# Attention heads turned and multiplied apart from the retention heads, masks made early, extraction columns placed between products

### What does this kernel compute?

```python
o_mla = latent_attention(q, k, v, k_c, v_c)               # 8 heads of 64: 512 columns
y_f = retention_chunkwise(q, k, v, log_gamma[0], state_f, False)
y_b = flip(retention_chunkwise(flip(q), flip(k), flip(v), log_gamma[1], state_b, True))
y = head_groupnorm(y_f + y_b, g_ret)                      # 4 heads of 128: 512 columns
o_ret = jax.nn.silu(gate) * y
o = jnp.concatenate([o_mla, o_ret], axis=-1) @ w_out[l]   # 256 x 1024 @ 1024 x 1024
x_new = x + gt1 * o
...
mod = jax.nn.silu(c) @ w_ada[l] + b_ada[l]
sh1, sc1, gt1, sh2, sc2, gt2 = jnp.split(mod[:, None, :], 6, axis=-1)
h = modulate(rmsnorm(x_new, g_norm2[l]), sh2, sc2)
```

### What does the change do?

The attention heads' half of `o` is transposed before retention's products, the retention half after the first unit of `w_out`; the products accumulate in banks 4 to 7. The decay masks are computed during the input projections; `diff` stays in the constants, and two attention tiles lie in buffer 0 of `wh` and `wl`, so unit 14 is split after the head norms. The retention output lies by head pairs in banks 2 and 3 and is normalised pair by pair. The causal attention of the second stack is treated alike. Groups 2, 5 and 9 are extracted whole before the transposes. The columns of groups 1, 3, 6, 7 and 8 are multiplied in between the products of a weight unit, and a gate (groups 1 and 8) after that unit.

```diff
-_spread(7, range(94, 102))
-_spread(8, [104, 105, 109, 110, 111, 112, 113, 114])
+_spread(7, range(95, 103))
+_spread(8, [105, 106, 109, 110, 111, 112, 113, 114])
 _spread(9, [118, 119, 120, 121, 122, 123, 124, 127])
-EXTRACT_AFTER = {7: 1, 103: 7}
+EXTRACT_AFTER = {7: 1, 104: 7}
...
+            pe.wait_ge(o_ready, NT)
+            turn_heads_half(N_RET, o, 0)
             pe.wait_ge(rt_evac, 6)
...
-            turn(N_RET, o)
             for j in range(3):
-                acc_product(W_OUT + j, hh, hl, 2 * j, j == 0, False, 8 * N_RET)
+                if j == 1:
+                    turn_heads_half(N_RET, o, 1)
+                acc_product(W_OUT + j, hh, hl, 2 * j, j == 0, False, 8 * N_RET, None, HEADS_BANK)
...
+            take(2)
+            take(3)
+
+            dve.wait_ge(in_const, 16)
+            dve.wait_ge(lg_exp, 1)
...
+            for h in range(RH):
+
+                link(nc.vector.tensor_scalar(mask[:, h, 0:2, :], diff, lg[:, 1, 4 + h:5 + h], None, ALU.mult))
...
+            take(4)
...
+            decay(0)
+            decay(1)
             evac_low(N_RET, hl, hh, (0, 1))
+            decay(2)
+            head_stats(0)
+            decay(3)
+            head_norms(0)
+            head_stats(1)
+            head_norms(1)
+            take(14)
+            evac_low(N_RET, hl, hh, (2,))
...
-            def extract_and_turn(g, n, x_base):
-
-                extract_columns(g)
-                turn(n, xn, (0,))
-                pe.wait_ge(x_ready, x_base + 3)
-                extract_gate(g)
-                turn(n, xn, (1,))
+            def extract_then_turn(g, n):
+
+                extract(g)
                 pe.wait_ge(ex_taken, EX_BASE[g] + 1)
+                turn(n, xn)
+                pe.wait_ge(ex_taken, EX_BASE[g + 1])
...
+            def column_products(g, j0, j1):
+
+                c0, c1 = EX_COLS[GROUPS[g][0]]
+                for j in range(j0, min(j1, c1 - c0)):
+                    c = c0 + j
+                    ins = nc.tensor.matmul(ps[:, EX_BANKS[g][0], j:j + 1], acc[:, c * P:(c + 1) * P], ones[:, 0:1],
+                                           start=True, stop=True, skip_group_check=True)
+                    if c == c1 - 1:
+                        ins.then_inc(ex_done, 1)
...
                     if u + h == 6:
                         pe.wait_ge(in_const, 16)
                         pe.wait_ge(evac, 14)
-                        extract(1)
-                    rows_product(u + h, tiles, [ps[:, b, :] for b in banks], 512, 4 * h, 4, h == 0, h == 1)
+                    rows_product(u + h, tiles, [ps[:, b, :] for b in banks], 512, 4 * h, 4, h == 0, h == 1, None,
+                                 1 if u + h == 6 else None)
+                    if u + h == 6:
+                        extract_gate(1)
...
-                                 8 * N_MIX2)
+                                 8 * N_MIX2, 8 if (b, h) == (1, 0) else None)
+                    if (b, h) == (1, 0):
+                        extract_gate(8)
...
             queries_gates(0)
-            extract(8)
...
+                if h == 12:
+                    pe.wait_ge(fo_gated, NT)
+                    turn_heads_half(N_FOX, o_f, 0)
             fox_values(FH - 1)
-            turn(N_FOX, o_f)
             for j in range(3):
-                acc_product(WO + j, hh, hl, 2 * j, j == 0, False, 8 * N_FOX)
+                if j == 1:
+                    turn_heads_half(N_FOX, o_f, 1)
+                acc_product(WO + j, hh, hl, 2 * j, j == 0, False, 8 * N_FOX, None, HEADS_BANK)
```

More of the change, by code:

```diff
@@ L167 @@
 WHOLE = (R_C, R_RET, R_LN, R_KH, R_QH)
-RT_N = [1 if r in WHOLE else 2 for r in range(17)]
+RT_N = [1 if r in WHOLE and r != R_RET else 2 for r in range(17)]
+MS_STEP = {R_C: 1, R_RET: 2, R_LN: 4, R_KH: 5, R_QH: 6}
 RT_BASE = [sum(RT_N[:r]) for r in range(len(RT_N) + 1)]
@@ L278, in build @@
         rkt = in_r("rkt", 4, [P, RH, 2 * TOK])
[L279 to L282, removed]
+        mask = in_r("mask", 16, [P, RH, 4, TOK])
+        mt = gate[:, 1, :].rearrange("p (j k t) -> p j k t", j=2, k=NT)
+        pr = in_r("pr", 40, [P, 2, 4, TOK])
         gh = in_r("gh", 0, [P, NFF, TOK], F32R)
@@ L700, in evac_low, with residual @@
                                                 ALU.subtract).then_inc(t_lo, 1)
-            def residual(t, parts, slot, r, ready):
+            def residual(t, parts, slot, r, ready, bank):
                 for i, cc in enumerate(parts):
@@ L716, in residual, with both_rows @@
                     nc.vector.tensor_tensor(x[:, t, cc], x[:, t, cc], xn[:, t, cc], ALU.add).then_inc(x_ready, 1)
-            def both_rows(place, last_unit, slot, r, x_base):
-                residual(0, whole, slot, r, ((acc_done, 2 * place + 1),))
-                residual(1, halves, slot, r, ((acc_done, 2 * place + 2), (w_used, split_no(last_unit) + 1)))
+            def both_rows(place, last_unit, slot, r, x_base, bank=0):
+                residual(0, whole, slot, r, ((acc_done, 2 * place + 1),), bank)
+                residual(1, halves, slot, r, ((acc_done, 2 * place + 2), (w_used, split_no(last_unit) + 1)), bank)
                 dve.wait_ge(x_ready, x_base + 3)
@@ L777, in _ @@
             evac_low(N_X, hl, hh, range(4))
-            for u in range(2, 5):
-                take(u)
+            take(2)
+            take(3)
+            dve.wait_ge(in_const, 16)
+            dve.wait_ge(lg_exp, 1)
+            nc.vector.tensor_scalar(lg[:, 0, :], lg[:, 1, :], -1.0, None, ALU.mult)
+            link(nc.vector.tensor_scalar(lg[:, 2, :], lg[:, 1, :], -float(TOK), None, ALU.mult))
+            for h in range(RH):
+                link(nc.vector.tensor_scalar(mask[:, h, 0:2, :], diff, lg[:, 1, 4 + h:5 + h], None, ALU.mult))
+                nc.vector.scalar_tensor_tensor(mask[:, h, 0:2, :], diff, lg[:, 0, h:h + 1], mask[:, h, 0:2, :],
+                                               ALU.mult, ALU.min).then_inc(arg_ready, 1)
+            take(4)
             dve.wait_ge(sq_done, SQ_BASE[R_C + 1])
@@ L820, in _ @@
             take(W_UQ)
-            take(14)
             for t in range(4):
@@ L856, in _, with decay @@
                                         ps[:, t, :].rearrange("p (h c) -> p h c", h=MLA_H),
[L857 to L869, removed]
+                                        bcast(prec[:, t:16:2], 2, MLA_V), ALU.mult).then_inc(o_ready, 1)
+            def decay(h):
                 dve.wait_ge(mask_ready, h + 1)
@@ L896, in _, with places, head_stats @@
-            evac_low(N_RET, hl, hh, (0, 1))
+            def places(g):
+                return [(4 * g + 2 * t + i, t, 2 * g + i, ps[:, 2 + g, t * TOK + i * RDK:t * TOK + (i + 1) * RDK])
+                        for t in range(NT) for i in range(2)]
+            def head_stats(g):
+                dve.wait_ge(y_done, 2 * g + 2)
+                c = R_AT[R_RET] + 4 * g
+                for j, _, _, y in places(g):
+                    ins = nc.vector.bn_stats(bns[:, j, :], y)
+                link(ins)
+                for j, _, _, _ in places(g):
+                    ins = nc.vector.bn_aggr(bna[:, j, :], bns[:, j, :])
+                link(ins)
+                nc.vector.tensor_scalar(ms[:, c:c + 4], bna[:, 4 * g:4 * g + 4, 1], EPS, None, ALU.add)\
+                    .then_inc(ms_ready, 1)
@@ new lines, in head_norms @@
+            def head_norms(g):
+                c = R_AT[R_RET] + 4 * g
+                dve.wait_ge(rt_ready, RT_BASE[R_RET] + g + 1)
+                link(nc.vector.reciprocal(rs[:, c:c + 4], rt[:, c:c + 4]))
+                for t in range(NT):
+                    for j, t_, h, y in places(g):
+                        if t_ == t:
+                            ins = nc.vector.tensor_scalar(o[:, t, HALF + h * RDK:HALF + (h + 1) * RDK], y,
+                                                          bna[:, j, 0:1], rs_of(R_RET, j), ALU.subtract, ALU.mult)
+                    link(ins)
+                    cc = slice(2 * g * RDK, (2 * g + 2) * RDK)
+                    to = o[:, t, HALF + cc.start:HALF + cc.stop]
+                    ins = nc.vector.tensor_tensor(to, to, rg[:, t, cc], ALU.mult)
+                    if g == 1:
+                        ins.then_inc(xn_ready, 1)
@@ L906, in next_rows @@
                 normalise(r, 0, whole)
+                if group is not None:
+                    extract_gate(group)
                 normalise(r, 1, halves)
@@ L910, in next_rows @@
                 evac_low(n, hl, hh, (2, 3))
-                if group is not None:
-                    extract_gate(group)
-            both_rows(0, W_OUT + 3, 0, None, X_FF0)
+            both_rows(0, W_OUT + 3, 0, None, X_FF0, HEADS_BANK)
             next_rows(R_FF0, N_FF0, 2, 18)
@@ L1212, in squares, with root @@
                     nc.scalar.activation(sqj[:, 0:n], src, ACT.Square, accum_out=ss[:, c:c + 1]).then_inc(sq_done, 1)
-            def root(r):
-                c0, c1 = R_AT[r], R_AT[r + 1]
-                act.wait_ge(ms_ready, WHOLE.index(r) + 1)
```

(93 more changed lines are left out.)

138 lines of the change are left out of this document (63 added, 75 removed).

### What did one profiled run look like?

One profiled execution on the slowest core, in us unless ns is written; L12 is line 12 of the kernel. 1 busy time (PEld: TensorE's weight loads), 2 busy tenths in 40 slices (PEclk: granted clock), 3 DMA queues, 4 the chain that ended last, 5 costly groups with the idle time before them and its releaser, 6 DMA issues.

```text
span 1269.5 us, 18181 instructions
## 1 busy us (share of the span) xinstructions
PE 1165.3 (92%) x7032; PEld 1005.6 (79%) x7032; DVE 835.5 (66%) x867; ACT 594.9 (47%) x858; POOL 244.1 (19%) x169
## 2 busy tenths in 40 slices
PE   5899898889999998979979999998988898999997
PEld 1677567669999776879869998886766786999986
DVE  3784755577896968786765675857958757444434
ACT  4642555346655346434464443336435546444433
POOL 1004501004666301010002232200202000223300
PEclk9999999889999998989989998998998998999999
DMA  9784720037876986956437876974948303565550
GB/s 334 284 326 176 272 100 10 25 108 240 293 244 232 351 296 202 329 184 238 162 113 259 300 274 229 346 254 141 327 158 298 133 1 104 166 195 178 187 198 34
DMA packets 124383, 263.43 MB, mean 208 GB/s; under 512 B 8313, under 2 KB 76481, under 8 KB 114081
## 3 DMA queue, kind: packets, MB, share of 16 engines
q1 hardware_dynamic: 121553, 254.29, 57.2%
q0 software_dynamic: 2768, 8.28, 2.2%
HBM read 261.50 MB, written 1.05 MB: 207 GB/s over the span
## 4 chain that ended last, share of the span: by engine, by line
PE 70%; DVE 15%; issue 6%; ACT 5%; DMA 3%; SPq 1%; POOL 0%; DVEq 0%; ACTq 0%; POOLq 0%
PE ps L1670 20%; PE ps L1671 19%; PE ps L1672 19%; DVE wl L567 3%; DVE acc L579 2%; ACT wh L1193 2%; DMA raw<-in_w_in_dram 2%; PE ps L1695 1%; DVE x L716 1%; PE ps L1928 1%; PE ps L1752 1%; PE ps L1944 1%; PE ps L1769 1%; PE ps L1914 1%; DVE xn L714 1%
## 5 line engine op out<-in xcount | busy, mean ns | idle before, releaser
L567 DVE TENSOR_TENSOR wl<-raw,wh 128x2048 fp32r<-128x2048 f32 (+1 forms) x154 | 352.9, 2292 | 278.2 <-ACT wh L1193 278.0
L1193 ACT ACTIVATE wh<-raw 128x2048 fp32r<-128x2048 f32 (+1 forms) x154 | 291.8, 1895 | 369.1 <-PE ps L1672 368.6
L1670 PE MATMUL ps<-hh,wh 128*128 128x256 f32 (+1 forms) x1192 | 342.1, 287 | 17.4 <-DVE hl L699 9.3
L1671 PE MATMUL ps<-hl,wh 128*128 128x256 f32 (+1 forms) x1192 | 340.0, 285 | 0.0
L1672 PE MATMUL ps<-hh,wl 128*128 128x256 f32 (+1 forms) x1192 | 340.0, 285 | 0.0
L1670 PEld LDWEIGHTS ps<-hh,wh 128*128 128x128 f32 (+1 forms) x1192 | 229.7, 193 | 21.0 <-DVE hl L699 6.9
L1671 PEld LDWEIGHTS ps<-hl,wh 128*128 128x128 f32 (+1 forms) x1192 | 229.3, 192 | 0.2
L1672 PEld LDWEIGHTS ps<-hh,wl 128*128 128x128 f32 (+1 forms) x1192 | 229.2, 192 | 0.2
L2369 POOL TENSOR_TENSOR gl<-hid,gh 128x256 f32 (+1 forms) x66 | 101.8, 1542 | 318.8 <-ACT gh L1513 318.8
L579 DVE SCALAR_TENSOR_TENSOR acc<-au,cs,acc 128x2048 f32<-128x2048 f32 x56 | 139.1, 2484 | 20.5 <-DMA acc<-in_ada_b_dram 15.2
L1670 PE MATMUL ps<-wh,hh 128*128 128x512 f32 (+1 forms) x352 | 140.4, 399 | 13.2 <-DVE wl L567 4.7
(11 more groups left out here) (316 smaller groups left out, 1472.5 us busy)
## 6 DMA issues: line engine op xcount, KB each, us to landing
au<-in_ada_w_dram SPq DMA_DIRECT2D x48, 1024.0 KB, 7.1
raw<-in_ffn_w_gu_dram SPq DMA_DIRECT2D x88, 512.0 KB, 4.7
raw<-in_w_up_dram SPq DMA_DIRECT2D x44, 512.0 KB, 4.8
raw<-in_ffn_w_down_dram SPq DMA_DIRECT2D x44, 512.0 KB, 4.5
au<-in_w_ada_dram SPq DMA_DIRECT2D x18, 1024.0 KB, 6.3
raw<-in_a_w_in_dram SPq DMA_DIRECT2D x32, 512.0 KB, 4.9
raw<-in_w_down_dram SPq DMA_DIRECT2D x22, 512.0 KB, 4.7
raw<-in_w_in_dram SPq DMA_DIRECT2D x16, 512.0 KB, 5.5
```

The source lines that it names most:

```text
L567: nc.vector.tensor_tensor(wl[:, s % 2, 0:n], raw[:, u % RAW, 0:n], wh[:, s % 2, 0:n].bitcast(F32), ALU.subtract).then_inc(lo_done, 1)
L1193: nc.scalar.activation(wh[:, s % 2, 0:n], raw[:, u % RAW, 0:n], ACT.Copy).then_inc(hi_done, 1)
L1670: nc.tensor.matmul(to, lh, rh, start=start, stop=False, skip_group_check=True)
L1671: nc.tensor.matmul(to, lh, rl, start=False, stop=False, skip_group_check=True)
```

### How long did it take before?

| | before |
|---|---|
| time, median of 3 runs | 1265.69 us (1265.44 to 1265.77) |
| the profiled execution | 1271.29 us, span 1269.5 us |
| mean granted TensorE clock | 0.959 |
| TensorE / VectorE / ScalarE / GpSimd busy | 92% / 66% / 47% / 19% |
| share of the chain that ended last: TensorE / VectorE | 70% / 15% |
| granted clock, 215 to 229 us (retention) | 0.88 |
| granted clock, 229 to 240 us (head norms, transposes) | 0.72 |
| granted clock, 1030 to 1036 us (end of the causal attention) | 0.72 |
| gate extraction between the two turns, three places | 3.25, 3.07 and 3.41 us |
| extraction of 16 columns, two places | 3.46 and 3.47 us |

### What did the forecast say?

TensorE, 92% busy, was taken as the bound, so only its stalls and the half clock after them count. 5 + 7 + 2.5 + 7.5 − 5 − 1.5 = 15.5 us saved gave 1250 us, 8 in 10 between 1240 and 1260.

### Did it help?

New time over old: 0.9892, so faster.

| | before | after |
|---|---|---|
| time, median | 1265.57 us (1263.96 to 1265.77, 4 runs) | 1248.45 us (1247.36 to 1250.33, 4 runs) |
| ratio after to before | | 0.9892, 95% interval 0.9866 to 0.9917 |
| the profiled execution | 1271.29 us, span 1269.5 us | 1250.33 us, span 1248.5 us |
| TensorE busy, rest of the span | 1165.3 us, 104.2 us | 1154.1 us, 94.4 us |

The kernel is 17.1 us faster. Where a range further down reaches 1266.46 or 1272.25 us, its highest execution is one of a slower kind that any kernel shows at times; the median given with the range counts it, the ratio does not.

The account below looks back on a forecast made before the run.

Parts of the forecast that it names:

- columns between products save nothing: Columns multiplied between a weight unit's products: no time saved, because their weight loads remain.
- retention: From attention's end to the first output product: early masks save 5 us, output products hiding the second norm 7 us.
- gates: Gate broadcast products at three places between transposes, moved beside the residual's VectorE work: about 2.5 us each, 7.5 us saved.
- group 8: Accumulator cleared some 5.5 us later, and TensorE's wait for VectorE with it: 5 us lost.
- causal attention: Step after the causal attention, 2.4 us of transposes and about 4 us around them: 2.5 us saved.
- projections: The early extraction ending one product later, and mask work moved among the projections: 1.5 us lost together.
- The counter-case: Masks starve projections of weight halves, late clearing idles TensorE into half clock: some 20 us, about 1270 us; slower 0.05.

Follow-up runs that it names:

- five variants: Changed kernel with heads turned together, masks late, both, gates between turns, or group 8 first: 1248.85, 1246.50, 1248.47, 1245.50, 1238.64 us.
- second trace of the changed kernel: The changed kernel profiled again with no edit, on the chip of three of the variants: 1249.26 us, ratio to before 0.9849.

### Why was the prediction right, and where it was not?

The forecast was 15.5 us saved, 1250 us; measured were 17.1 us, 1248.45 us. The direction, the range and the largest terms held. One step failed outright, that columns between products save nothing. The terms of the sum came to 16.0 us in the two traces against 15.5 us, because their misses nearly cancelled (retention +2.6, gates +1.5, group 8 +0.1, causal attention −1.8, projections −1.9 us); what the sum left out gave 5.1 us more.

**The main cause** is the stretch from the end of the first attention to the last product with `w_out`: 58.03 us before, 43.45 us after, 14.6 us of the 21.0 us between the two traces. The first output product starts as soon as the last retained product ends, where TensorE stood for the norms, and there is no wait for masks; with the idle time went the half clock (0.91 before, 1.00 after), which accounts for 4.8 us of the 14.6 us (TensorE busy 48.04 and 43.24 us). With the heads turned together again, and nothing else changed, this stretch took 52.08 us; with the masks late alone 47.44 us; with both 53.33 us, so that 4.7 us of the 14.6 us are not taken apart. This is shown for the stage. It is not shown for the whole time: with both undone the kernel took 0.9852 of the time of the kernel before, and the changed kernel on the same chip 0.9849.

**Why undoing it did not cost the time.** In both traces of the changed kernel the extraction of group 7 (one set of modulation vectors, summed over the partitions on TensorE between weight products), some 550 us later, ran at a mean clock of 0.82 and took 37.17 and 37.16 us. In the traces of five variants with the same instructions at that place it ran at 1.00 and took 30.8 us. So 6.4 us of the 9.9 us that the undone stage cost came back there, and 2.3 us in the projections, against the first trace of the changed kernel (0.8 us against the second, whose projections took 98.77 us); that the same holds for the executions without a trace is inferred. One of the five, with group 8 extracted ahead of its unit again, had exactly the changed kernel's instructions up to and through that place, so neither the code there nor the code ahead decides it, and what does is open. The Trainium skill ("TensorE: Matmul & The Clock Gate", section "What's actually happening") says that the activity window is free-running and that the point where the clock changes depends on where in it the first matmul lands. Taken over to the middle of a kernel, the same work reached at another time may get another clock. The traces agree in so far as that place was reached at 800.27 and 798.53 us in the two traces at half clock and at 800.69 us in the one at full clock; no run moved the time alone.

**Retention, term by term.** The step said 5 us for the early masks and 7 us for the products that hide the norms, 12 us; it was 14.6 us. The mechanism was right, the size a little short: eight transposes were taken at 2 us, twice, from rows at half clock, and took 1.03 and 1.04 us at the full clock. The early masks themselves are worth only 4.0 us in the stretch, and cost 2.5 us in the projections.

**The gates' broadcast products moved ahead of the transposes.** Said 7.5 us; the three places gave 2.98, 2.61 and 3.39 us, 9.0 us. With them between the transposes again the places took 6.8 us longer. The step spoke of time hidden beside VectorE's work. Of the 9.0 us, 6.4 us are shorter busy time of as many products: the clock was 0.73, 0.78 and 0.80 over the three places and is 1.00.

**Causal attention.** For the same split of the heads at its end the sum had 2.5 us, and 0.7 us came: the term was mis-sized. The first half's transposes put evacuations into ScalarE's and VectorE's queues in the middle of the loop; the exponentials behind them are late, TensorE waits 1.5 us, and the half clock follows (0.93 over the stretch, 0.97 before). This is read from the trace; no run undid this part. The wait of 2.7 us at the end is gone, as the step had it.

**Group 8.** Its gate is extracted after the weight unit, so the accumulator `acc` is cleared and refilled later. The step said that this costs 5 us; it cost 4.9 us, and with the extraction put ahead of its unit again the stretch fell by 5.9 us, which nothing later took back. That kernel took 1238.64 us, the lowest median of all, 0.9817 of the kernel before (0.9763 to 0.9871). This part of the change is a loss.

**Projections.** Said 1.5 us for the masks and the first extraction together; it was 3.35 us, 2.5 us of it the masks. In the second trace of the changed kernel 1.5 us of it were gone, with the clock at 1.00 over the projections and not 0.98.

**The step that failed: "columns between products save nothing: their weight loads remain".** The weight loads do remain: three one-column products, which the trace shows as six passes, take 0.59 us at full clock between two wide ones, about 0.1 us a pass, and 32 passes in a block take 3.47 us, 0.11 us each. But the step looked at time per instruction alone. After a block of 16 columns the clock fell in the trace of before (0.72 from 388 to 393 us), without any idle time ahead. Put back as a block they made the stretches 1.15 and 1.53 us longer at groups 3 and 6.

**What the sum left out.** The start of group 7 moved by one weight unit. Before, VectorE stood 5.3 us for the bias, TensorE 3.2 us for VectorE, and half clock followed; that stretch fell by 7.6 us with the columns. With the start at the old unit again 3.1 us of it returned; the columns account for 1.5 us; the remaining 3.0 us were not isolated, with the clock up from 0.94 to 1.00 (before, it was 0.57 over the 5 us behind that wait). Against it stands the extraction of group 7 with +6.15 us: 37.17 us at half clock, and 30.8 us at full clock in the five variants, where 31.02 us were before. The two together are −1.5 us, and many small stretches gave another 3.6 us, so that a sum without any of them came out near the time. The total owes more to luck than the terms do.

**The counter-case.** It said that the moved mask work starves the projections and the late clearing idles TensorE into the half clock more than once, 20 us in all, and gave 1270 us. Against gains of 22 us, 20 us in all give about 1264 us; 1270 us needs them on top of the 6.5 us already in the sum. The two places cost 3.35 and 4.9 us.

### What carries over to other kernels?

When the profile shows a wait at a serial norm between two chains of products, split the operand of the second chain by its source: the half that is ready is transposed and multiplied while the other is normalised. Where a buffer is cleared behind an extraction, keep the extraction early even when its products would fit elsewhere; the refill is the longer chain. And judge a part of a change by its own stretch, between the same two instructions of both traces, before the whole time: here parts worth 4 to 10 us in their stage did not show in the medians, and in the traces the granted clock elsewhere made up for most of it.

### What did the runs show of the hardware?

- With TensorE busy without a break, the granted clock still fell to half after 16 columns in a row (products with one moving column: 3.5 us): 0.73 over the 5 us from 746 us, and 0.98 as the mean over the stretch of 73.02 us against 1.00 for the same work interleaved in 71.49 us.
- The same instructions at the same place took 37.17 and 37.16 us in two executions of one kernel and 30.76 us in a kernel identical up to there. In the traced executions of the former TensorE ran at 0.50 for 10 us while busy all the time, after one pause of 1.2 us; in the latter at 1.00 after the same pause.
- Half clock is as large a cost as idle time here: 11.2 us of the 21.0 us between the traces is busy time of the same 7032 matmuls.
